# Reordering ScalarE's evacuations and table load and VectorE's low parts in a decoder layer on eight cores

## Chip, cores and metric

The kernel runs on one Trainium2 chip, as one program on 8 cores without communication: each core computes 64 of the 512 tokens' outputs. The metric is the device time of the slowest core in microseconds (us). TensorE (PE) multiplies, ScalarE (ACT) and VectorE (DVE) do the elementwise work, GpSimd (POOL) a little at the start, and SyncE (SP) issues nearly all DMAs.

## The reference

One layer of a decoder with three post-norm blocks, in fp32:

```python
x = layer_norm(ALPHA * x + mix, ln1_g, ln1_b)        # mix: 4 forgetting, 4 differential, 8 dilated heads, @ w_o
x = layer_norm(ALPHA * x + memory_cross_attention(x, mem, w_mq, w_mkv, w_mo), ln2_g, ln2_b)
x = layer_norm(ALPHA * x + conv_glu_ffn(x, w_up, conv_w, conv_b, w_down), ln3_g, ln3_b)

def conv_glu_ffn(x, w_up, conv_w, conv_b, w_down):
    u = causal_depthwise_conv3(x @ w_up, conv_w) + conv_b
    g, val = split(u, 2)
    return (gelu(g) * val) @ w_down
```

Sizes: 512 tokens, width 1024, 16 heads of 64, memory of 256 tokens with 4 heads of 256, inner width 2816.

## The kernel before, in words

**Stream of strips.** All weights come as 130 strips of 128 x 1024 fp32 (0.5 MB) in the order in which PE uses them: keys, values, queries (24 strips), then `wo`, `mq`, `mk`, `mv`, `mo` (8 each), then groups of four `up` strips with two `down` strips between them, three groups late. SP loads them in that order (`load`, L567) into 13 slots of a ring, later 21 slots. A load waits until its slot's last user has made the low part of its strip (or, for strips used unsplit, until PE has used it), and all later loads queue behind it.

**Splitting.** Most strips are multiplied in three passes of a faster fp32 form: a high part (`round_strip` on ACT, L1142, into `w_hi`, `w_hi_more` or `w_hi_last`), a low part that is strip minus high part (`split_low` on DVE, L1457, into `w_lo`, ...), and products hi*hi, hi*lo, lo*hi. Four, later six and eight places hold the parts; a rounding waits for `split_used`, PE's count of finished strips, until its place is free. The steps are written in program order on each engine, so an instruction that waits holds back all behind it on its engine.

**The places of the change.** (1) Self-attention runs in 16 slots (`HALVES`), each with half of a strip of the second value and key group (strips 16 to 23) on PE and the softmax steps of a head. At slot 7 the values are complete (`split_used` 20) and their four PSUM banks are evacuated by `keep_values(1)`: token tiles 0 and 2 by ACT (L1153), 1 and 3 by DVE. The key strips of slots 8 to 15 reuse the banks; the first one waits for tile 0. In the same slot ACT rounds strip 23 (`GROUP_B + PARTS + 3`), which waits for `split_used` 20 too, and copies the probabilities (`keep_probs`, L1226). (2) Memory attention: for each pair of heads g, PE makes eight columns of probabilities times memory (`weigh_memory(g, f)`, L983) in three PSUM banks in turn; ACT rounds each to `weighted_hi` (L1327), DVE makes `weighted_lo` (`low_weighted`, L1754), and that frees the bank. `memory_values` (L999) multiplies them with the `mv` strips, `project("mo", ...)` (L736) follows, then the second norm. (3) The second norm: `find_rstd(1, NQ)` (ACT Ln and Exp, L1275 and L1276), DVE's scaling, transposes, `round_pair` (`in_hi`, L1287). Then eleven groups i of the gated MLP: PE multiplies four `up` strips (`up(i, q)`, L1067); after q = 1 of the next group it turns the result (`turn_up(i)`, L1076), for which ACT must have evacuated it (`keep_up(i)`, L1382). ACT rounds strips eight ahead (`round_ahead`), computes the first taps (L1391) and gelu (L1400), DVE makes low parts, the other taps and the gate. From group 3 on, `down` (L1096) takes two strips per group. ACT's Ln and Exp use one table set and gelu another; the set is changed by hand (L1420).

Of the kernel before, what the change touches and what calls it, by code (L numbers as in the profile page):

```python
# [47 lines left out]
KT = D // P  # L48
# [60 lines left out]
def split_index(kind, n):  # L109
    return SPLIT_OF[UNIT_AT[kind, n]]  # L110
# [4 lines left out]
FIRST_WO, FIRST_MV, FIRST_MO = [split_index(kind, 0) for kind in ("wo", "mv", "mo")]  # L115
FIRST_UP = sum(1 for u in SPLIT_UNITS if u < UNIT_AT["up", 0])
# [96 lines left out]
def taken_up(s):  # L213

    if s < 6 or is_diff(s):
        return [s]
    return [s, s + 1] if s % 2 == 0 else []
# [22 lines left out]
HALVES = 2 * (N_EARLY - GROUP_B)  # L240


def score_step(slot):

    if slot < STEPS_A:
        return slot
    return slot - 2 if STEPS_A <= slot - 2 < HEADS else None


def turn_step(slot):  # L250

    if 0 <= slot - 2 < STEPS_A:
        return slot - 2
    return slot - 4 if STEPS_A <= slot - 4 < HEADS else None
# [28 lines left out]
def build_layer(nc, stream, x_window, x_query, mem_rows, mem_cols, params, tables, last_norm, gate_sums, out):  # L283
# [8 lines left out]
    with ctx:  # L292
# [256 lines left out]
        def col(c, n=1):  # L549
            return cols[:, c:c + n]  # L550
# [578 lines left out]
        def _(act):  # L1129
# [8 lines left out]
            def round_strip(n):  # L1138
                u = SPLIT_UNITS[n]
                act.wait_ge(slot_loaded[SLOT[u]], 16 * LOADS[u])  # L1140
                part_free_wait(act, n)
                act.activation(part(True, n), slot(u), ACT.Copy).then_inc(part_hi, 1)  # L1142
# [7 lines left out]
            def keep_values(g):  # L1150
                act.wait_ge(split_used, VALUES_END[g])
                for tok in (0, 2):
                    act.activation(v_tok[:, tok, 512 * g:512 * (g + 1)], ps[:, tok, :], ACT.Copy)\  # L1153
                        .then_inc(v_evac_act, 1)
# [60 lines left out]
            def exps(s):  # L1215
                for m in MAPS_OF[s]:
                    act.wait_ge(scored, m + 1)
                    row = prob[:, m % 4, :]
                    act.activation(row, row, ACT.Exp, bias=neg_max[:, m:m + 1], scale=-1.0,  # L1219
                                   accum_out=den[:, m:m + 1]).then_inc(exp_done, 1)  # L1220
# [8 lines left out]
            def square(p):  # L1229
                act.wait_ge(o_evac, RMS_PAIRS[p] + 1)  # L1230
                act.activation(sq[:, p, :], act_t[:, 2 + p, :], ACT.Square).then_inc(squared, 1)

            def find_rms(p):
                act.wait_ge(rms_summed, p + 1)
                act.wait_ge(ones_made, 4)
                act.activation(sq[:, p, :], ps[:, 6, 0:NQ], ACT.Ln, scale=1.0 / HD, bias=eps[:, :])\
                    .then_inc(rms_scaled, 1)
                act.wait_ge(rms_scaled, 2 * p + 1)
                act.activation(sq[:, p, :], sq[:, p, :], ACT.Exp, scale=-0.5).then_inc(rms_scaled, 1)

            for slot_n in range(HALVES):
                if slot_n >= 1 and score_step(slot_n - 1) is not None:
                    for t in taken_up(score_step(slot_n - 1)):
                        exps(t)
                s = turn_step(slot_n)
                if s is not None and s >= 3 and (s - 3) // 2 in RMS_PAIRS and s % 2 == 1:
                    square(RMS_PAIRS.index((s - 3) // 2))
                if s in RMS_STEPS:
                    find_rms(RMS_STEPS.index(s))
                if slot_n % 2 == 1 and slot_n < HALVES:  # L1250
                    round_strip(GROUP_B + PARTS + slot_n // 2)
                    if slot_n >= HALVES // 2:
                        keep_keys(slot_n // 2)
                    elif slot_n == HALVES // 2 - 1:
                        keep_values(1)
                if s is not None:
                    keep_probs(s)
            round_strip(FIRST_WO + 4)
# [14 lines left out]
            def find_rstd(n, rows):  # L1273
                act.wait_ge(ln_var[n], 1)
                chain(act.activation(ln_var_col[0:rows, :], mean_var[0:rows, 1:2], ACT.Ln, bias=eps[0:rows, :]))  # L1275
                ins = act.activation(rstd_col[0:rows, :], ln_var_col[0:rows, :], ACT.Exp, scale=-0.5)  # L1276
                if n > 0:
                    ins.then_inc(ln_rstd, 1)
                    return
                chain(ins)  # L1280

                act.activation(rstd_diag[:, :], ident[0:NQ, 0:NQ], ACT.Copy, scale=rstd_col[:, :]).then_inc(ln_scale, 1)
# [83 lines left out]
            for n in range(FIRST_UP, FIRST_UP + 5):  # L1366
                round_strip(n)
            find_rstd(1, NQ)
            for c in range(4):
                round_pair(1, c)  # L1370
            for n in range(FIRST_UP + 5, FIRST_UP + LATE_PARTS):
# [5 lines left out]
            def keep_up(i):  # L1377
                act.wait_ge(split_used, SPLIT_OF[UNIT_AT["up", 4 * i + 3]] + 1)
                if i >= 2:
                    act.wait_ge(up_turned, i - 1)  # L1380

                act.activation(up_out[:, i % 2, :], ps[0:NQ, UP_BANKS[i % 2], :], ACT.Copy,  # L1382
                               scale=cols[0:NQ, COL_VALID:COL_VALID + 1]).then_inc(up_evac, 1)

            def first_taps(i, g):

                if i >= 2:
                    act.wait_ge(gelu_done if g == 0 else gate_made, i - 1)
                act.wait_ge(up_turned, i + 1)
                for j in (2 * g, 2 * g + 1):  # L1390
                    ins = act.activation(conv[:, i % 2, j, :],  # L1391
                                         ps[:, UP_T_BANKS[g][i % 2], j % 2 * NQ + HALO:(j % 2 + 1) * NQ], ACT.Identity,
                                         bias=col(COL_CONV_B + 4 * i + j), scale=col(COL_TAP[2] + 4 * i + j))
                ins.then_inc(last_taps, 1)
# [7 lines left out]
            def round_ahead(kind, j):  # L1402

                if is_native(kind, j):
                    return
                n = SPLIT_OF[UNIT_AT[kind, j]] + LATE_PARTS
                if n < N_SPLIT:
                    round_strip(n)

            for i in range(GROUPS):  # L1410
                round_ahead("up", 4 * i)
                if i >= 1:
                    first_taps(i - 1, 0)
                round_ahead("up", 4 * i + 1)
                if i >= 1:
                    first_taps(i - 1, 1)
                round_ahead("up", 4 * i + 2)
                keep_up(i)
                if i == 0:
                    act.preload_act_table_set("gelu_apprx_tanh_and_others")  # L1420
                round_ahead("up", 4 * i + 3)
                if i >= 1:
                    gelus(i - 1)
# [11 lines left out]
        def _(vec):  # L1435
# [17 lines left out]
            def split_low(n):  # L1453
                u = SPLIT_UNITS[n]
                vec.wait_ge(part_hi, n + 1)
                part_free_wait(vec, n)
                vec.tensor_tensor(part(False, n), slot(u), part(True, n).bitcast(F32), ALU.subtract)\  # L1457
                    .then_inc(part_lo_vec, 1)
# [71 lines left out]
            def keep_values(g):  # L1530
                vec.wait_ge(split_used, VALUES_END[g])
                for tok in (1, 3):
                    vec.tensor_copy(v_tok[:, tok, 512 * g:512 * (g + 1)], ps[:, tok, :]).then_inc(v_evac_vec, 1)
# [217 lines left out]
            def low_weighted(g, f):  # L1751
                use = KT * g + f
                vec.wait_ge(weighted_hi_done, use + 1)
                vec.tensor_tensor(weighted_lo[:, f, :], ps[:, MEMO_BANKS[use % len(MEMO_BANKS)], 0:2 * NQ],  # L1754
                                  weighted_hi[:, f, :].bitcast(F32), ALU.subtract).then_inc(weighted_lo_done, 1)

            def low_values(g):

                ks = slice(4 * g, 4 * g + 4)
                vec.wait_ge(mv_hi_done, g + 1)  # L1760
                vec.tensor_tensor(in_lo[:, ks, 0:NQ], ps[:, MV_T_BANKS[g], 0:4 * NQ].rearrange("p (k q) -> p k q", k=4),
                                  in_hi[:, ks, 0:NQ].bitcast(F32), ALU.subtract).then_inc(mv_lo_done, 1)

            def split_lows(first, end):
                for n in range(first, end):
                    split_low(n)
# [11 lines left out]
                    find_max(1)  # L1778
            divide(1)
            keep_turned(1)  # L1780
            split_lows(FIRST_MV + 5, FIRST_MO + 2)
            for f in range(KT):
                low_weighted(1, f)
            low_values(0)
            split_lows(FIRST_MO + 2, FIRST_UP)
            low_values(1)

            split_lows(FIRST_UP, FIRST_UP + 5)
# [202 lines left out]
```

## Time and profile before

| | |
|---|---|
| Runs | 327.17 us median of 3 (326.86 to 327.19) |
| Profiled execution | 327.32 us, span 325.4 us on the slowest core |
| Spans of the cores | 323.1 to 325.4 us |
| PE busy | 307.8 us (95%) |
| DVE, ACT busy | 205.6 us (63%), 171.8 us (53%) |
| DMA | 74.89 MB, mean 230 GB/s; busy all the time from 203 to 305 us |

Times in the rows are microseconds from the span's start. Matmuls are pipelined: the next starts before the modelled end of the one before, so starts are compared, not ends. Idle time of an engine matters only where PE waits for it.

### The profile page before, as it was taken

The numbers are of one execution on the slowest core, as the hardware profiler recorded it, in microseconds if no ns is written. First come the engines' busy times: TensorE is split into PE (matmuls) and PEld (weight loads), VectorE is DVE, ScalarE is ACT, GpSimd is POOL, SyncE is SP. The second block draws the span as 40 slices with busy tenths as digits, with TensorE's granted clock in tenths as the row PEclk, the third lists the DMA queues.
The fourth block names the chain that finished last, engine by engine and source line by source line (L and its number), as shares of the span: only waits on it lengthen the run. The fifth ranks groups of instructions, "written<-read, shape, count | busy, mean of one in ns | idle before, by whom it ended". The sixth has DMA issues, their size and how long they took to land.

```text
span 325.4 us, 4770 instructions; the slowest of 8 cores (323.1 to 325.4 us)
## 1 busy us (share of the span) xinstructions
PE 307.8 (95%) x1725; PEld 211.1 (65%) x1725; DVE 205.6 (63%) x422; ACT 171.8 (53%) x311; POOL 24.0 (7%) x21
## 2 busy tenths in 40 slices
PE   6799999999998999998999999899898999999991
PEld 5587788666776877665369999776565555555530
DVE  2751144596959468796014447778799998886243
ACT  3743122585456245560125557574499977776350
POOL 0039812300000000000000000000000000000000
PEclk9599999999999999999999999999999999999998
DMA  6999976298100032377999970999999999999401
GB/s 168 321 279 365 326 266 197 68 285 293 66 0 0 2 129 67 129 251 234 311 333 328 350 265 1 323 306 333 335 333 354 303 331 335 345 341 313 183 1 32
DMA packets 21157, 74.89 MB, mean 230 GB/s; under 512 B 2373, under 2 KB 2501, under 8 KB 20813
## 3 DMA queue, kind: packets, MB, share of 16 engines
q1 hardware_dynamic: 20538, 71.30, 66.9%
q10 hardware_dynamic: 597, 3.30, 3.3%
q8 instruction: 13, 0.21, 0.3%
q14 instruction: 9, 0.07, 0.1%
HBM read 74.32 MB, written 0.27 MB: 229 GB/s over the span
## 4 chain that ended last, share of the span: by engine, by line
PE 83%; DVE 6%; ACT 4%; issue 3%; DMA 2%; SPq 0%; ACTq 0%; DVEq 0%
PE ps L1067 15%; PE ps L675 15%; PE ps L693 12%; PE ps L736 10%; PE ps L1096 6%; PE ps L939 4%; PE ps L867 4%; PE ps L999 3%; PE ps L774 2%; PE ps L950 2%; DMA x_raw<-x_window 2%; PE ps L983 2%; DVE w_lo L1457 2%; PE ps L814 2%; PE ps L789 1%
## 5 line engine op out<-in xcount | busy, mean ns | idle before, releaser
L1142 ACT ACTIVATE w_hi<-ring 128x1024 fp32r<-128x1024 f32 x51 | 53.5, 1061 | 33.8 <-PE ps L675 12.7
L1457 DVE TENSOR_TENSOR w_lo<-ring,w_hi 128x1024 fp32r<-128x1024 f32 x45 | 54.3, 1230 | 10.7 <-ACT w_hi L1142 9.7
L675 PE MATMUL ps<-x_hi,w_hi 128*128 128x512 f32 x64 | 27.1, 424 | 4.6 <-DVE x_lo L1475 3.5
L675 PE MATMUL ps<-x_hi,w_lo 128*128 128x512 f32 x64 | 26.0, 406 | 0.0
L675 PE MATMUL ps<-x_lo,w_hi 128*128 128x512 f32 x64 | 26.0, 406 | 0.0
L693 PE MATMUL ps<-w_hi,x_hi 128*128 128x512 f32 x64 | 25.9, 404 | 0.0
L693 PE MATMUL ps<-w_hi,x_lo 128*128 128x512 f32 x64 | 25.0, 391 | 0.0
L693 PE MATMUL ps<-w_lo,x_hi 128*128 128x512 f32 x64 | 25.0, 390 | 0.0
L1219 ACT ACTIVATE prob_rows<-prob_rows,neg_max 66x512 f32<-66x512 f32 x20 | 14.3, 717 | 13.7 <-DVE neg_max L1579 13.7
L1508 DVE TENSOR_TENSOR k_lo<-ps,k_hi 128x512 fp32r<-128x512 f32 x8 | 5.5, 691 | 25.3 <-ACT k_hi L1148 25.3
L1391 ACT ACTIVATE bias_rows<-ps,cols 128x64 f32<-128x64 f32 x44 | 15.0, 403 | 11.3 <-PE ps L1076 11.3
L675 PEld LDWEIGHTS ps<-x_hi,w_hi 128*128 128x128 f32 x64 | 12.7, 198 | 10.3 <-DVE x_lo L1475 3.6
L1067 PE MATMUL ps<-w_hi,in_hi 128*66 128x512 f32 x44 | 17.8, 404 | 0.4 <-ACT in_hi L1287 0.4
L1579 DVE CUSTOM_DVE_ANT_0 prob_rows<-ps,bias_rows 66x512 f32<-66x512 f32 x20 | 13.0, 684 | 7.5 <-issue 7.1
L1067 PE MATMUL ps<-w_hi,in_lo 128*66 128x512 f32 x44 | 17.3, 393 | 0.0
L1067 PE MATMUL ps<-w_lo,in_hi 128*66 128x512 f32 x44 | 17.3, 392 | 0.0
L614 POOL TENSOR_TENSOR w_lo<-ring,w_hi 128x1024 fp32r<-128x1024 f32 x6 | 14.3, 2398 | 18.1 <-ACT w_hi L1142 18.1
L1809 DVE SCALAR_TENSOR_TENSOR bias_rows<-ps,cols,bias_rows 128x64 f32<-128x64 f32 x44 | 10.3, 277 | 8.1 <-ACT bias_rows L1391 8.1
L1457 DVE TENSOR_TENSOR w_lo_more<-ring,w_hi_more 128x1024 fp32r<-128x1024 f32 x11 | 13.4, 1220 | 2.9 <-ACT w_hi_more L1142 2.9
L693 PEld LDWEIGHTS ps<-w_hi,x_hi 128*128 128x128 f32 x64 | 12.0, 188 | 4.9 <-issue 2.5
L867 PE MATMUL ps<-ring,tab_rows 128*68 128x512 f32 x32 | 14.2, 593 | 0.5 <-DVE tab_rows L1698 0.5
L1457 DVE TENSOR_TENSOR w_lo_last<-ring,w_hi_last 128x1024 fp32r<-128x1024 f32 x11 | 13.4, 1220 | 2.0 <-ACT w_hi_last L1142 1.8
(246 smaller groups left out, 664.2 us busy)
## 6 DMA issues: line engine op xcount, KB each, us to landing
ring<-stream SPq DMA_DIRECT2D x97, 512.0 KB, 10.5
extra<-stream SPq DMA_DIRECT2D x19, 512.0 KB, 11.6
prob_rows<-stream SPq DMA_DIRECT2D x6, 512.0 KB, 11.4
forget_rows<-stream SPq DMA_DIRECT2D x6, 512.0 KB, 13.2
x_raw<-x_window SPq DMA_DIRECT2D x8, 256.0 KB, 7.9
ring<-stream SPq DMA_DIRECT2D x4, 256.0 KB, 7.2
mem_t<-mem_cols ACTq DMA_DIRECT2D x1, 1024.0 KB, 10.7
mem_tok<-mem_rows ACTq DMA_DIRECT2D x1, 1024.0 KB, 15.3
```

The costliest lines, as they stand in the source:

```text
L614: pool.tensor_tensor(part(False, n), slot(u), part(True, n).bitcast(F32), ALU.subtract).then_inc(part_lo_pool, 1)
L675: mm = pe.matmul(ps[:, bank, :], w[:, rows], x[:, k, :], start=(k == 0 and t == 0), stop=(k == KT - 1 and t == 2))
L693: mm = pe.matmul(ps[:, tok, :], x[:, 2 * q + k, ts], w[:, cs], start=(q == 0 and k == 0 and t == 0), stop=(q == 3 and k == 1 and t == 2))
L736: mm = pe.matmul(ps[0:width, banks[h], :], x[:, n, 0:width], w[:, cs], start=(n == 0 and t == 0 and fresh), stop=(n == KT - 1 and t == 2))
L867: mm = pe.matmul(ps[0:NX, MQ_BANKS[h], :], x1[:, n, :], slot(u)[:, 512 * h:512 * (h + 1)], start=(n == 0), stop=(n == KT - 1))
L939: mm = pe.matmul(ps[:, MEMQ_BANKS[j % 2], h * NQ:h * NQ + WIDE], slot(u)[:, c:c + P], act_flat[:, f * NQ:f * NQ + WIDE], start=(k == 0), s ...
L1067: mm = pe.matmul(ps[0:NQ, UP_BANKS[i % 2], :], x[:, k, 0:NQ], w[:, cs], start=(k == 0 and t == 0), stop=(k == KT - 1 and t == 2))
L1096: mm = pe.matmul(ps[OWN * h:OWN * (h + 1), DOWN_BANK, :], gated[:, i, :], slot(u)[:, 512 * h:512 * (h + 1)], start=False, stop=(i == FT - ...
L1142: act.activation(part(True, n), slot(u), ACT.Copy).then_inc(part_hi, 1)
L1219: act.activation(row, row, ACT.Exp, bias=neg_max[:, m:m + 1], scale=-1.0, accum_out=den[:, m:m + 1]).then_inc(exp_done, 1)
L1391: ins = act.activation(conv[:, i % 2, j, :], ps[:, UP_T_BANKS[g][i % 2], j % 2 * NQ + HALO:(j % 2 + 1) * NQ], ACT.Identity, bias=col(COL_C ...
L1457: vec.tensor_tensor(part(False, n), slot(u), part(True, n).bitcast(F32), ALU.subtract)\
```

## The change

In slot 7 ACT copies its values (`keep_values(1)`) ahead of rounding strip 23, not behind it. DVE, behind the second softmax of the memory attention, makes the low parts of the `mv` strips 5 to 7 alone, then those of the eight `weighted` columns, and the low parts of `mo` 0 and `mo` 1 come behind them. ACT evacuates up group 0 one rounding earlier, and loads gelu's table set right behind the Exp of the second norm, not behind that evacuation. No computation is added or taken away.

```diff
@@ ACT, slots of self-attention
-                if slot_n % 2 == 1 and slot_n < HALVES:
+                if slot_n == HALVES // 2 - 1:
+                    keep_values(1)
+                if slot_n % 2 == 1:
                     round_strip(GROUP_B + PARTS + slot_n // 2)
                     if slot_n >= HALVES // 2:
                         keep_keys(slot_n // 2)
-                    elif slot_n == HALVES // 2 - 1:
-                        keep_values(1)
@@ ACT, second norm
             find_rstd(1, NQ)
+            act.preload_act_table_set("gelu_apprx_tanh_and_others")
             for c in range(4):
                 round_pair(1, c)
@@ ACT, groups of the MLP
                 round_ahead("up", 4 * i + 1)
                 if i >= 1:
                     first_taps(i - 1, 1)
+                if i == 0:
+                    keep_up(i)
                 round_ahead("up", 4 * i + 2)
-                keep_up(i)
-                if i == 0:
-                    act.preload_act_table_set("gelu_apprx_tanh_and_others")
+                if i >= 1:
+                    keep_up(i)
                 round_ahead("up", 4 * i + 3)
@@ DVE, memory attention
             keep_turned(1)
-            split_lows(FIRST_MV + 5, FIRST_MO + 2)
+            split_lows(FIRST_MV + 5, FIRST_MV + KT)
             for f in range(KT):
                 low_weighted(1, f)
+            split_low(FIRST_MO)
             low_values(0)
-            split_lows(FIRST_MO + 2, FIRST_UP)
+            split_lows(FIRST_MO + 1, FIRST_UP)
             low_values(1)
```

## Rows read from the trace of the kernel before

**Rows 1.** Chain that ended last, shares of the span by engine.
```profile
PE 83%; DVE 6%; ACT 4%; issue 3%; DMA 2%; SPq 0%; ACTq 0%; DVEq 0%
```

**Rows 2.** Stretches: length, busy PE, PEld, DVE, ACT, POOL, granted clock, DMA share, GB/s.
```profile
240.00:318.00 78.00, 76.96 (x361) 38.77 (x360) 59.66 (x134) 56.68 (x101) 0.00 (x0) 1.00 0.83 280
305.00:306.00 1.00, 1.00 (x5) 0.60 (x6) 0.00 (x0) 0.00 (x0) 0.00 (x0) 1.00 0.13 53
```

**Rows 3.** Timeline of PE at three places: start, us, operation, [idle before <- releaser].
```profile
103.82 0.43 PE L789 MATMUL ps<-ident,prob_rows 66*128 66x66 f32 x4 [0.21 <-DVE prob_rows L1594]
105.39 0.47 PE L675 MATMUL ps<-x_hi,w_hi 128*128 128x512 f32 x1 [1.14 <-ACT v_tok L1153]
...
108.29 0.69 PE L814 MATMUL ps<-prob_t,v_tok 128*64 128x66 f32 x16
...
202.71 1.51 PE L983 MATMUL ps<-forget_rows,mem_tok 128*128 128x132 f32 x12
205.59 0.72 PE L983 MATMUL ps<-forget_rows,mem_tok 128*128 128x132 f32 x4 [1.36 <-DVE weighted L1754]
...
239.69 0.40 PE L1067 MATMUL ps<-w_hi_more,in_lo 128*66 128x512 f32 x1
240.16 0.47 PE L1076 MATMUL ps<-ident,tab_rows 66*128 66x66 f32 x4
...
245.76 0.39 PE L1067 MATMUL ps<-w_hi,in_lo 128*66 128x512 f32 x1
247.12 0.46 PE L1076 MATMUL ps<-ident,tab_rows 66*128 66x66 f32 x4 [0.97 <-ACT tab_rows L1382]
```

**Rows 4.** Timeline of ACT, slot 7.
```profile
103.71 1.06 ACT L1142 ACTIVATE w_hi<-ring 128x1024 fp32r<-128x1024 f32 x1 [0.66 <-PE ps L693]
104.67 1.06 ACT L1153 ACTIVATE v_tok<-ps 128x512 f32<-128x512 f32 x2
105.63 0.39 ACT L1226 ACTIVATE prob_t<-ps 128x264 f32<-128x264 f32 x1
```

**Rows 5.** Timeline of DVE, first and second pass of the memory columns.
```profile
192.80 0.29 DVE L1754 TENSOR_TENSOR weighted<-ps,weighted 128x132 fp32r<-128x132 f32 x1 [0.33 <-ACT weighted L1327]
...
200.70 4.63 DVE L1457 TENSOR_TENSOR w_lo<-ring,w_hi 128x1024 fp32r<-128x1024 f32 x4
```

**Rows 6.** Timeline of ACT, first column of the second pass.
```profile
203.36 0.28 ACT L1327 ACTIVATE weighted<-ps 128x132 fp32r<-128x132 f32 x1 [0.72 <-PE ps L983]
```

**Rows 7.** Timeline of PE: first pass, first matmul on `mo`, last strip.
```profile
191.84 1.51 PE L983 MATMUL ps<-forget_rows,mem_tok 128*128 128x132 f32 x12
...
214.79 0.40 PE L736 MATMUL ps<-w_hi,in_hi 128*66 128x512 f32 x1
...
317.42 1.03 PE L1096 MATMUL ps<-ring,mem_q_flat 128*64 128x512 f32 x4
```

**Rows 8.** Chain that ended last, in order of time: start, us, what; before the second norm.
```profile
217.99 8.35 PE ps L736 x36
```

**Rows 9.** Timeline of ACT, second norm and first groups of the MLP.
```profile
227.66 0.20 ACT L1276 ACTIVATE den<-den 66x1 f32<-66x1 f32 x1
229.96 0.31 ACT L1287 ACTIVATE in_hi<-tab_rows 128x132 fp32r<-128x132 f32 x1 [2.10 <-DVE tab_rows L1700]
...
238.49 1.05 ACT L1142 ACTIVATE w_hi_more<-ring 128x1024 fp32r<-128x1024 f32 x1
239.44 0.67 ACT L1382 ACTIVATE tab_rows<-ps,cols 66x512 f32<-66x512 f32 x1
240.13 1.28 ACT L1420 ACT_TABLE_LOAD   x1
241.42 1.06 ACT L1142 ACTIVATE w_hi_last<-extra 128x1024 fp32r<-128x1024 f32 x1
...
246.39 0.68 ACT L1382 ACTIVATE tab_rows<-ps,cols 66x512 f32<-66x512 f32 x1
246.96 1.06 ACT L1142 ACTIVATE w_hi<-forget_rows 128x1024 fp32r<-128x1024 f32 x1
```

## The prediction, before the result was known

> **What bounds the kernel now.** I read the chain of waits first: PE holds 83% of the span [rows 1], and from 100 us on nearly every piece of it is PE. The table of stretches confirms it: in 240 to 318 us PE is busy 76.96 of 78 us at a granted clock of 1.00, the upper level (2.4 GHz) [rows 2]. So an edit on ACT or DVE is worth only the idle time of PE that it removes, and only if nothing else holds PE at the same place. The third view is therefore the timeline of PE around the three places that the diff touches. Each has one gap: 1.14 us ended by ACT's value copy, 1.36 us ended by a DVE low part of `weighted`, and 0.97 us ended by ACT's evacuation of the up projection, with a smaller delay one group earlier [rows 3]. The timelines of ACT and DVE there say what they did just before.
>
> **Part A, values ahead of a rounding (slot 7).** Key unit 4 reuses bank 0 and may start once ACT has copied token tile 0 out of it. ACT comes free for both instructions at the same moment (both wait for `split_used` 20): it rounds the strip at 103.71 and copies at 104.67; PE's first matmul starts at 105.39, 0.72 after the copy's start [rows 3, 4]. Exchanged, the copy starts at 103.71 and PE at 103.71 + 0.72 = 104.43. PE's transposes of that slot start at 103.82 and take a few tenths, so PE is there by about 104.1 and ACT stays what ends the wait, only earlier. Gain 105.39 - 104.43 = 0.96 us. What the exchange pushes back is the rounding of strip 23, by the two copies (0.96, from 104.67 to 105.63). PE multiplies that strip in slots 14 and 15, seven slots on, each with twelve matmuls of 0.23 us, so nobody waits for it here. The third in ACT's queue, the copy of the probabilities, still starts at 105.63 since the sum ahead of it is the same; it ends at 106.02, and PE wants it for the weighing that starts at 108.29 now, 107.33 after [rows 3, 4]. Cover 1.3 us. If it were gone, A would be worth less by what is lacking. A loss is excluded, as no queue gets longer. Bounds 0.8 to 1.0; I take 0.96, the direct difference.
>
> **Part B, memory columns ahead of two strips (198 to 209 us).** DVE splits five strips in a row after the second softmax; four of them are the row of 4.63 us from 200.70, so DVE is free at about 205.3, whereas the first `weighted` column was rounded by ACT at 203.36 already [rows 5, 6]. PE uses three banks in turn: it starts the three first products at 202.71 and the fourth at 205.59, when the first low part has cleared its bank [rows 3]. The change leaves three strips ahead of the columns (mv 5 to 7), and these end two steps of 1.14 us earlier, at about 202.97. DVE then waits for ACT, not ACT's output for DVE. The first pass over the same loop shows the pace without strips in the way: PE starts at 191.84, DVE's first low part starts at 192.80, 0.96 later, and takes 0.29 [rows 5, 7]. So the first bank is clear at 202.71 + 0.96 + 0.29 = 203.96; three products take 1.51 us [rows 3], so PE is through at about 204.2. The fourth starts at 204.2 in place of 205.59: 1.4 us. The handover from DVE to PE adds a tenth or two, which bounds it below at 1.2; the later columns, which also came in a cluster, could give 0.2 more, so above at 1.6. I take 1.4.
> What B moves back: the low part of `mo` 0 goes behind the eight columns. They follow PE's pace of 0.45 us each, so the last is done near 207.7, mo 0 near 208.9 (before: 204.2), then `low_values(0)`, then mo 1 near 210.4. PE's first matmul on mo 0 is at 214.79 now [rows 7], 213.4 after: cover 4.5 us; mo 1 comes one unit (six matmuls, 1.4 us) later, with 4.4 us. The seven lows from mo 1 on close up without gaps at 1.14 us each and end near 217.2, while PE needs mo 7 after 220. SP's queue is moved too: the loads of up 9 and up 10 wait for the low parts of mo 0 and mo 1, and every later load queues behind them on SP. If every later landing slid by the whole 4.7 us, the stream that ends between 305 and 306 us [rows 2] would end at 310.7; PE takes the last strip at 317.42 now [rows 7], about 313.7 after. So it is hidden by 3 us even then; and I expect no slide, as six loads (each 0.5 MB, near 1.6 us at the rate of the stream) are still under way when up 9 is asked for. Cost taken: nothing; bound 0.5, if a rounding on ACT waits for its strip. Between the end of B and the second norm the chain is PE without a gap (36 matmuls in 8.35 us as its last piece [rows 8]), so the 1.4 us reaches the norm.
>
> **Part C, evacuation of up group 0 and gelu's table.** (1) The table load leaves the busy stretch. It starts at 240.13 and the next rounding at 241.42; without it that rounding would follow the evacuation (239.44 plus 0.57, the step from 246.39 to 246.96) at 240.01. ACT's queue gets 1.41 us shorter [rows 9]. Its new place is behind the Exp of the second norm (227.66 to 227.86); ACT is idle there for 2.10 us until 229.96 [rows 9]. The load of 1.28 us fits with 0.8 us to spare: cost nothing; if the cover were gone, what it lacks goes on the path, since `in_hi` holds PE. (2) The evacuation comes one rounding earlier, 238.49 in place of 239.44. PE's transposes follow it by 0.72 (239.44 to 240.16), so would be allowed at 239.2; PE itself comes at 239.69 + 0.23 = 239.92, the usual step being 8.35 / 36 [rows 8]. Gain 240.16 - 239.92 = 0.24 us [rows 3, 9]. (3) One group later, the evacuation starts at 246.39 and the transposes at 247.12, against 245.76 + 0.23 = 245.99 by PE's pace: a stall of 1.13 us [rows 3, 9]. ACT has no gap from 241.42 to there, so the shorter queue brings the evacuation to 244.98 and allows PE at 245.71. PE, itself 0.24 earlier, arrives at 245.75. The stall goes whole, but with 0.04 us to spare, so this term has the widest bounds: 0.9 to 1.13. C together: 1.37 us, bounds 1.1 to 1.4. Late next is DVE, whose queue of low parts and taps is longer than a group of PE; but strips are split some eight units ahead, and from group 3 on the down matmuls make PE's group longer again.
> The Trainium skill ("ScalarE: Activation LUTs", What ACT_TABLE_LOAD costs) speaks against (1): about 1283 ns for the load plus about 1380 ns for a drain, 2.66 us for each switch of sets. By it the load would outlast the idle time at its new place by 0.6 us. The trace has the same load, 1.28 us, with ACT's next instruction at its end and only 0.12 us ahead of it [rows 9]; I go by the trace.
>
> **Sum.** 0.96 + 1.4 + 1.37 = 3.73 us. The three are in series on PE, and PE's work between them is fixed, so they add up; the order on the engines is that of the program, so I expect the same of all cores. The profiled execution took 327.32 us (span 325.4 and 1.9 around it), so 323.6; it lies 0.15 above the median of the runs, which makes 323.5 us, 1.1% faster. All bounds at their best: 4.0 (323.2); at their worst: 0.8 + 1.2 + 1.1 - 0.5 = 2.6 (324.6).
>
> **Rivals.** R1, ACT stays late in group 1. The spare time is 0.04 us; if the copies that PE's own shift brings closer cost ACT some tenths, or the low part of a strip arrives late, most of the 1.13 us stays: 324.4. Against: ACT's queue has nothing new in it. R2, the table load stalls ACT for longer than its row says, because behind an Exp the engine empties first. If that doubles the 1.28 us, the load ends at 227.86 + 2.56 = 230.42, `in_hi` comes 0.5 us late and PE with it: 324.0. The 0.12 us ahead of the load at 240.13 speak against it [rows 9]. The Trainium skill's figure of the section named would make it 324.1. R3, B's wait is replaced: three banks and a round trip PE, ACT, DVE, PE that holds each later product, or mo's lows come late: 1 us less, 324.5. The first pass speaks against it. R4, on the other side: with the gaps gone PE has no pause from 104 us on, and the granted clock falls in part of the run. Its price: 3.73 us of gain are lost once 214 us of PE work run 1.7% slower, beyond that the kernel gets slower (at 3% less clock, 6.4 - 3.7: 329.9). Against: the clock was 1.00 in 240 to 318 us at 99% busy. R5, the change does not do what it says, for instance the same semaphore is reached in the same order: no change, 327.2. The diff does exchange the instructions in each queue, so this is small.
>
> **How the numbers follow.** Forecast 0.72, R1 0.09, R2 0.05, R3 0.07, R4 0.03, R5 0.04. The likeliest case gives 323.5; 322.9 to 324.7 holds it with R1 to R3 and, below, a scatter of a few tenths in the slowest core and twice the upper surplus of B. R4 and R5 stay outside. About 0.2% (0.65 us) is what can be told from no change: faster 0.93, same 0.04, slower 0.03.
>
> **What would show each step.** A: PE's gap before key unit 4 falls from 1.14 to about 0.2 us, still ended by the value copy. B: the gap of 1.36 us is gone, DVE waits for ACT before the first column, mo 0's low part starts right behind the last. C: the table load stands between the Exp and the first `in_hi` with `in_hi` no later after the Exp than now, and no gap ahead of either transposes. The stretch behind 255 us is as long as before and only starts 3.7 us earlier. Wrong would be: a new wait of PE on a `mo` strip or of ACT on a DMA behind 210 us, or a clock below 1.00 behind 24 us.

## The result and the profile after

| | before | changed |
|---|---|---|
| First comparison, median | 327.18 us (4 runs) | 323.62 us (4 runs, 323.05 to 323.94) |
| Ratio | | 0.9869 (95% interval 0.9842 to 0.9896) |
| Profiled execution | 327.32 us, span 325.4 | 323.64 us, span 321.7 |
| Spans of the cores | 323.1 to 325.4 us | 319.5 to 321.7 us |

The sign and the places were as forecast, the size was not quite: 323.5 us was forecast with 322.9 to 324.7 as range. The medians give 323.62, but the ratio, which weighs all runs (one of before at 329.96 among them), gives 0.9869 x 327.17 = 322.88 us, just below the lower end. So the question is where the terms of the sum were too small, and what moves a comparison of this kernel by a microsecond. Some executions, of the kernel before as of others, take some per cent longer with a lower granted clock on one die; ratios and medians are of the rest.

The chain that ended last, by engine, answers to [rows 1]; ACT's share has gone from 4 to 1%, PE's has risen:

```profile
PE 88%; DVE 5%; DMA 3%; issue 2%; ACT 1%; SPq 1%; DVEq 0%; ACTq 0%
```

PE's timeline after (core 3; of the lines of before, those behind L1368 have moved by one to three lines) answers to [rows 3]:

```profile
104.29 0.43 PE L789 MATMUL ps<-ident,prob_rows 66*128 66x66 f32 x4 [0.21 <-DVE prob_rows L1596]
104.86 0.47 PE L675 MATMUL ps<-x_hi,w_hi 128*128 128x512 f32 x1
...
202.16 2.03 PE L983 MATMUL ps<-forget_rows,mem_tok 128*128 128x132 f32 x16
204.03 0.41 PE L874 MATMUL ps<-ident,bias_rows 66*128 66x66 f32 x4
...
237.52 0.40 PE L1067 MATMUL ps<-w_hi_more,in_lo 128*66 128x512 f32 x1
237.77 0.42 PE L1076 MATMUL ps<-ident,tab_rows 66*128 66x66 f32 x4
...
243.31 0.39 PE L1067 MATMUL ps<-w_hi,in_lo 128*66 128x512 f32 x1
243.57 0.47 PE L1076 MATMUL ps<-ident,tab_rows 66*128 66x66 f32 x4
```

None of the three idle times is left; the four products of the memory columns run as one group of 16 matmuls. ACT and DVE in the same places, answering to [rows 4, 5, 9]:

```profile
104.12 1.08 ACT L1153 ACTIVATE v_tok<-ps 128x512 f32<-128x512 f32 x2 [0.59 <-PE ps L693]
105.09 1.06 ACT L1142 ACTIVATE w_hi<-ring 128x1024 fp32r<-128x1024 f32 x1
...
225.75 1.28 ACT L1369 ACT_TABLE_LOAD   x1
227.83 0.31 ACT L1287 ACTIVATE in_hi<-tab_rows 128x132 fp32r<-128x132 f32 x1 [0.80 <-DVE tab_rows L1702]
...
236.36 0.67 ACT L1383 ACTIVATE tab_rows<-ps,cols 66x512 f32<-66x512 f32 x1
242.82 0.70 ACT L1383 ACTIVATE tab_rows<-ps,cols 66x512 f32<-66x512 f32 x1
```

```profile
200.17 2.35 DVE L1459 TENSOR_TENSOR w_lo<-ring,w_hi 128x1024 fp32r<-128x1024 f32 x2
203.12 0.30 DVE L1756 TENSOR_TENSOR weighted<-ps,weighted 128x132 fp32r<-128x132 f32 x1 [0.60 <-ACT weighted L1327]
...
206.92 1.22 DVE L1459 TENSOR_TENSOR w_lo<-ring,w_hi 128x1024 fp32r<-128x1024 f32 x1
208.05 0.43 DVE L1763 TENSOR_TENSOR in_lo<-ps,in_hi 128x264 fp32r<-128x264 f32 x1
```

The table load stands in ACT's idle time and 0.80 us of that is left; DVE waits for ACT ahead of the first column, and the low part of mo 0 follows the last column at once.

**A ruler that the start of a core can't disturb.** The cores do not reach slot 7 at the same time: in the profiled executions its transposes start between 101.55 and 105.44 us, by core and run, and the slowest core is the one that is there last, or within 0.1 us of it. What delays a core before slot 7 was not followed. A difference of spans between two kernels therefore holds up to some microseconds of chance. Distances between two starts on PE behind that point hold none of it; in every kernel but e8 they agree over the eight cores within 0.11 us. I measured six that join end to end, median of eight cores:

| Stretch of PE, start to start, us | before | changed | e1, A alone | e2, B alone | e3, C alone |
|---|---|---|---|---|---|
| A: slot 7's transposes to key unit 4 | 1.57 | 0.56 | 0.57 | 1.57 | 1.57 |
| key unit 4 to first product of the second pass | 97.32 | 97.33 | 97.32 | 97.29 | 97.28 |
| B: first product to second residual matmul (L1029) | 5.60 | 4.03 | 5.62 | 4.04 | 5.62 |
| second residual matmul to first up matmul | 22.01 | 22.02 | 22.00 | 22.01 | 22.00 |
| C: first up to first down matmul | 25.79 | 24.31 | 25.77 | 25.79 | 24.35 |
| first down matmul to the last swap (L1124) | 63.34 | 63.35 | 63.34 | 63.34 | 63.34 |

By it the change is worth 1.01 + 1.57 + 1.48 = 4.06 us, where the forecast summed to 3.73. Taken from the 327.17 us of before, 4.06 us give 323.11 us.

### The profile page after: what moved, and what is told of

Its sections match the earlier page's. It is cut to its first block, busy times and chain, and to the rows that moved or that the text cites. A ratio compares the mean times of both kernels' runs of the same rounds, so it can differ in the third digit from the quotient of the medians.

```text
span 321.7 us, 4770 instructions; the slowest of 8 cores (319.5 to 321.7 us)
## 1 busy us (share of the span) xinstructions
PE 307.5 (96%) x1725; PEld 211.1 (66%) x1725; DVE 205.8 (64%) x422; ACT 171.7 (53%) x311; POOL 24.0 (7%) x21
## 4 chain that ended last, share of the span: by engine, by line
PE 88%; DVE 5%; DMA 3%; issue 2%; ACT 1%; SPq 1%; DVEq 0%; ACTq 0%
PE ps L1067 19%; PE ps L675 13%; PE ps L693 11%; PE ps L736 10%; PE ps L1096 6%; PE ps L939 4%; PE ps L867 4%; PE ps L999 3%; DMA x_raw<-x_window 3%; PE ps L774 2%; PE ps L983 2%; PE ps L950 2%; PE ps L789 2%; PE ps L814 2%; PE ps L650 1%
## 5 line engine op out<-in xcount | busy, mean ns | idle before, releaser
L1459 DVE TENSOR_TENSOR w_lo<-ring,w_hi 128x1024 fp32r<-128x1024 f32 x45 | 55.1, 1243 | 10.8 <-ACT w_hi L1142 10.4
L693 PE MATMUL ps<-w_hi,x_hi 128*128 128x512 f32 x64 | 25.9, 405 | 0.0
```

The lines of the kernel that those rows point to most:

```text
L693: mm = pe.matmul(ps[:, tok, :], x[:, 2 * q + k, ts], w[:, cs], start=(q == 0 and k == 0 and t == 0), stop=(q == 3 and k == 1 and t == 2))
```

## Experiments

**Are there three separate gaps, and what is each worth (e1 to e4)?** The theory is that three gaps lie in series on PE. The rival is that one part alone is swallowed by a later gap. The distances expected for e1 to e4 were read from the trace of the changed kernel; open was whether each part shows them alone.

e1, A alone:

```diff
-                if slot_n % 2 == 1 and slot_n < HALVES:
+                if slot_n == HALVES // 2 - 1:
+                    keep_values(1)
+                if slot_n % 2 == 1:
                     round_strip(GROUP_B + PARTS + slot_n // 2)
                     if slot_n >= HALVES // 2:
                         keep_keys(slot_n // 2)
-                    elif slot_n == HALVES // 2 - 1:
-                        keep_values(1)
```

> Part A alone: in slot 7 ACT copies its values ahead of rounding strip 23, all else as before. Theory (three gaps in series on PE, each worth what the trace shows): from the start of slot 7's transposes (L789) to the first matmul of key unit 4 (L675) PE takes 0.57 us in place of 1.57, the stretches of B and C stay at 5.60 and 25.79 us, and the time falls by 1.0 us, to about 326.2. Rival (the three parts help each other, so that one alone is absorbed by a later gap): the first distance shrinks, but a later one grows by as much, no change of the time, 327.2.

Measured: ratio 0.9972 (0.9944 to 0.9999); A 0.57 us, B and C as before (5.62 and 25.77).

e2, B alone:

```diff
-            split_lows(FIRST_MV + 5, FIRST_MO + 2)
+            split_lows(FIRST_MV + 5, FIRST_MV + KT)
             for f in range(KT):
                 low_weighted(1, f)
+            split_low(FIRST_MO)
             low_values(0)
-            split_lows(FIRST_MO + 2, FIRST_UP)
+            split_lows(FIRST_MO + 1, FIRST_UP)
```

> Part B alone: on DVE the low parts of mo 0 and mo 1 go behind those of the eight memory columns. Theory: from the first product of the second pass (L983) to the second residual matmul (L1029) PE takes 4.03 us in place of 5.60, so 1.57 us less and not the 1.4 of the prediction, because three products take 1.35 us from start to start and not 1.51; A and C stay at 1.57 and 25.79. Time about 325.6. Rival by the prediction's sum: 1.4 us, 325.8. Rival (absorbed at the norm): 327.2.

Measured: ratio 0.9953 (0.9926 to 0.9979); B 4.04 us, A and C as before.

e3, C alone:

```diff
             find_rstd(1, NQ)
+            act.preload_act_table_set("gelu_apprx_tanh_and_others")
...
+                if i == 0:
+                    keep_up(i)
                 round_ahead("up", 4 * i + 2)
-                keep_up(i)
-                if i == 0:
-                    act.preload_act_table_set("gelu_apprx_tanh_and_others")
+                if i >= 1:
+                    keep_up(i)
```

> Part C alone: gelu's table load behind the Exp of the second norm and up group 0 evacuated one rounding earlier. Theory: from the first up matmul (L1067) to the first down matmul (L1096) PE takes 24.31 us in place of 25.79, 1.48 less; of that about 0.27 at the first transposes of a group and 1.13 at the second, the rest in the pace of the matmuls behind them. A and B stay at 1.57 and 5.60. Time about 325.7. Rival by the prediction's sum: 1.37 us at most.

Measured: ratio 0.9936 (0.9913 to 0.9959); C 24.35 us, A and B as before. The 1.44 us of the stretch are 0.9956 of the time, at the edge of that interval.

e4, the changed kernel in more rounds (no edit):

> The changed kernel as it is, in more rounds. Theory: 1.00 + 1.57 + 1.48 = 4.05 us less than the kernel before, so a ratio of 0.9876, about 323.1; the 0.9869 of the first comparison and the 3.56 us between its medians are both this with the scatter of the slowest core's start. Rival by the prediction's sum: 3.73 us, 0.9886, 323.5.

Measured: ratio 0.9881 (0.9835 to 0.9926), 323.60 us against 327.66.

What follows: each gap is there alone and none is swallowed; every stretch that an edit does not touch keeps its length within 0.05 us. The ratios agree with the stretches, but with intervals of 0.2 to 0.5% to either side they could not have measured a part by themselves. The experiments e5 to e9 below have one execution each, so only their stretches are read; the times were 326.20, 328.31, 326.45, 327.95 and 323.40 us.

**How do the halves of C work together (e5, e6)?** The prediction added a term for the hoisted evacuation (0.24) to one for the shorter queue (1.13).

e5, the table load alone is moved:

```diff
             find_rstd(1, NQ)
+            act.preload_act_table_set("gelu_apprx_tanh_and_others")
...
                 keep_up(i)
-                if i == 0:
-                    act.preload_act_table_set("gelu_apprx_tanh_and_others")
```

> One half of part C on the kernel before: the table load goes behind the Exp of the second norm, up group 0 is still evacuated behind the third rounding. Theory (ACT's queue decides when PE may turn group 1): the gap ahead of the first group's transposes stays at 0.50 us (start to start, usual step 0.23), that ahead of the second falls from 1.36 to about 0.23, and from the first up to the first down matmul PE takes about 24.6 us in place of 25.79. Rival (both halves are needed for the second gap): 25.5 or more.

e6, the evacuation alone is moved, with the load behind it:

```diff
+                if i == 0:
+                    keep_up(i)
+                    act.preload_act_table_set("gelu_apprx_tanh_and_others")
                 round_ahead("up", 4 * i + 2)
-                keep_up(i)
-                if i == 0:
-                    act.preload_act_table_set("gelu_apprx_tanh_and_others")
+                if i >= 1:
+                    keep_up(i)
```

> The other half of part C on the kernel before: up group 0 is evacuated one rounding earlier, with the table load still right behind it. Theory: the first gap falls to the usual 0.23 us, but ACT's queue up to the second evacuation is as long as before, so PE waits 0.27 us longer there: first to second transposes 7.23 us in place of 6.96, first up to first down matmul 25.79 as before, no gain. Rival (the terms add up, as the prediction's sum has them): 25.5 us.

Measured on C: e5 24.61 us, e6 25.77 us. PE's timeline of e5, the transposes of the first two groups:

```profile
240.36 0.46 PE L1076 MATMUL ps<-ident,tab_rows 66*128 66x66 f32 x4
246.24 0.41 PE L1076 MATMUL ps<-ident,tab_rows 66*128 66x66 f32 x4
```

and of e6:

```profile
241.08 0.41 PE L1076 MATMUL ps<-ident,tab_rows 66*128 66x66 f32 x4
248.29 0.46 PE L1076 MATMUL ps<-ident,tab_rows 66*128 66x66 f32 x4 [1.22 <-ACT tab_rows L1382]
```

The hoist alone is worth nothing: it lets PE go 0.27 us earlier into a second wait that is then 0.27 longer (7.22 us between the transposes, 6.96 before, and the idle time is 1.22 in place of 0.97). The load alone is worth 1.18 us. Together they give 1.48, because the moved load is what lets the hoist's 0.27 through. Both medians are within 0.02 us of what was expected (24.6 and 25.79), and the rival of e6, that the terms add up (25.5), falls.

**What is one strip ahead of the columns worth (e7)?**

```diff
-            split_lows(FIRST_MV + 5, FIRST_MO + 2)
+            split_lows(FIRST_MV + 5, FIRST_MO + 1)
             for f in range(KT):
                 low_weighted(1, f)
             low_values(0)
-            split_lows(FIRST_MO + 2, FIRST_UP)
+            split_lows(FIRST_MO + 1, FIRST_UP)
```

> Part B by half on the kernel before: only the low part of mo 1 goes behind the memory columns, that of mo 0 stays ahead. Theory (a strip ahead of the columns costs its 1.14 us once PE's third product is out): DVE is free for the first column 1.14 us earlier than before, the fourth product waits about 0.4 us still, and from the first product of the second pass to the second residual matmul PE takes 4.45 us (before 5.60, both moved 4.03). Rival (the wait is for ACT's rounding of the column): 4.03 as with both.

Measured: B 4.48 us. DVE and PE of e7, in that order:

```profile
201.15 3.49 DVE L1457 TENSOR_TENSOR w_lo<-ring,w_hi 128x1024 fp32r<-128x1024 f32 x3
204.56 0.74 DVE L1754 TENSOR_TENSOR weighted<-ps,weighted 128x132 fp32r<-128x132 f32 x3
```

```profile
203.14 1.51 PE L983 MATMUL ps<-forget_rows,mem_tok 128*128 128x132 f32 x12
204.90 0.72 PE L983 MATMUL ps<-forget_rows,mem_tok 128*128 128x132 f32 x4 [0.25 <-DVE weighted L1754]
```

One strip moved gives 1.12 us, a strip's whole 1.14; the second one gives the 0.45 that are left. DVE's queue was the cause, not ACT's rounding of the column, which would have given 4.03; with two strips moved, DVE waits for ACT ahead of each column.

**What cover does B use up (e8)?** In the changed kernel, the low part of mo 0 is computed three times more ahead of the real one:

```diff
                 low_weighted(1, f)
+            vec.wait_ge(part_hi, FIRST_MO + 1)
+            for _ in range(3):
+                chain(vec.tensor_tensor(part(False, FIRST_MO), slot(SPLIT_UNITS[FIRST_MO]),
+                                        part(True, FIRST_MO).bitcast(F32), ALU.subtract))
             split_low(FIRST_MO)
```

> The changed kernel with the low part of mo 0 computed three times more ahead of its real one on DVE, about 3.7 us of extra DVE work (the same values, only the last counts). It asks what cover part B uses up. Theory: the cover that counts is not the 4.5 us up to mo 0's own use but the end of DVE's queue: the low part of the second half of the values (low_values(1)) has 2.2 us, and the statistics of the second norm behind the five up strips only 0.6 us with 0.5 us of idle time ahead of them. PE waits about 1.5 us inside mo, and from the second residual matmul to the first up matmul it takes 24.6 us in place of 22.0. Rival (the prediction's cover of 4.4 us): 22.0, nothing lost. In both the loads that wait for the low part of mo 0 come later, and the last strip lands with PE still not waiting for it: first down matmul to the final swap 63.3 us.

Measured: 24.49 us from the second residual matmul to the first up matmul (17.84 became 19.53 up to the first of the 18 small warm-up matmuls ahead of the norm, 4.17 became 4.96 from there), and 63.34 from the first down matmul to the last swap. PE's timeline of e8, core 3:

```profile
220.96 0.45 PE L736 MATMUL ps<-w_hi_last,in_lo 128*66 128x512 f32 x1 [1.50 <-DVE in_lo L1763]
229.47 0.46 PE L874 MATMUL ps<-ident,bias_rows 66*128 66x66 f32 x4 [1.24 <-DVE bias_rows L1799]
230.19 0.46 PE L874 MATMUL ps<-ident,bias_rows 66*128 66x66 f32 x4 [0.26 <-DVE bias_rows L1799]
231.04 0.45 PE L1067 MATMUL ps<-w_hi,in_hi 128*66 128x512 f32 x1 [0.39 <-ACT in_hi L1287]
```

About 3.8 us more on DVE cost 2.5 us, where the prediction's cover of 4.4 us would have hidden them all. The strips' own uses were never late. Late were what stands behind them in DVE's queue: the low part of the values' second half, and the statistics of the norm. A second cost was not expected: in C this kernel took 25.6 to 25.9 us on five cores and 24.3 to 24.4 on the other three. The stretches of core 3 (columns as in [rows 2]) show it as a granted clock of 0.50, the lower level of 1.2 GHz:

```profile
230.00:232.00 2.00, 1.42 (x8) 0.93 (x9) 1.46 (x6) 0.44 (x2) 0.00 (x0) 0.98 0.97 334
232.00:234.00 2.00, 2.00 (x6) 1.10 (x5) 1.40 (x6) 0.50 (x2) 0.00 (x0) 0.50 1.07 373
234.00:236.00 2.00, 2.00 (x8) 1.10 (x7) 0.97 (x3) 1.75 (x3) 0.00 (x0) 0.67 1.02 303
236.00:238.00 2.00, 2.00 (x11) 1.12 (x9) 2.00 (x3) 2.00 (x3) 0.00 (x0) 1.00 0.85 279
```

**What does a table load cost behind the Exp (e9)?** The base is again the changed kernel:

```diff
             find_rstd(1, NQ)
+            act.preload_act_table_set("exp_and_others")
             act.preload_act_table_set("gelu_apprx_tanh_and_others")
```

> The changed kernel with a second table load (another set) ahead of gelu's behind the Exp of the second norm; nothing computed uses it. Theory by the rows: two loads take 2.56 us and little besides, from 225.75 to about 228.4, and the first rounding of in_hi, at 227.83 in the changed kernel, comes 0.5 to 0.6 us late: from the second residual matmul (L1029) to the first up matmul PE takes 22.5 to 22.6 us in place of 22.0. Rival (a second pause of 1.38 us beside each load, the Trainium skill's figure): 5.3 us for the two, 25.2 us. Open beside it: whether PE's longer pause ahead of the up matmuls again makes its clock fall on some cores; then the first up matmul to the first transposes take about 11.1 us there in place of 9.6.

Measured: 22.51 us from the second residual matmul to the first up matmul, and C 24.32 us (24.30 to 24.38 by core). ACT's timeline of e9:

```profile
224.82 0.20 ACT L1276 ACTIVATE den<-den 66x1 f32<-66x1 f32 x1
225.04 1.28 ACT L1369 ACT_TABLE_LOAD   x1
226.33 1.28 ACT L1370 ACT_TABLE_LOAD   x1
227.63 0.31 ACT L1287 ACTIVATE in_hi<-tab_rows 128x132 fp32r<-128x132 f32 x1
```

Each load takes 1.28 us and 0.01 to 0.02 us lie between; the second one costs PE 0.49 us, what sticks out of the idle time. From the first load's start to `in_hi` they are 2.59 us together. The Trainium skill ("ScalarE: Activation LUTs", What ACT_TABLE_LOAD costs) gives a total of 2.66 us for a switch, a drain included, which makes an estimate of 5.3 us for two; the measured 2.59 us decide against it here. R2 of the prediction, a load that stalls ACT for twice its row, falls too. The 0.12 us that the prediction read ahead of the load was counted from where the next rounding would have started (240.01); between the rows of the copy and of the load lie 0.02 us [rows 9]. The longer pause of PE (0.89 us ahead of the first up matmul, where it was 0.39) did not lower the clock.

e10, the changed kernel once more (no edit):

> The changed kernel again, to narrow the ratio. Theory: the sum of the three gaps as measured, 4.05 us, ratio 0.9876. Rival, the prediction's 3.73 us: 0.9886. The interval will not tell these two apart; it tells whether the time moves by what the stretches of the trace say, or by clearly more (0.985 or less) or less (0.990 or more).

Measured: ratio 0.9899 (0.9879 to 0.9919), 324.05 us (322.5 to 324.77). The distances are those of the changed kernel to 0.02 us. In this profiled execution core 5 comes to slot 7 only at 105.44 and has the longest span:

```profile
core 3: 321.8 us, clock 0.987
core 4: 320.7 us, clock 0.990
core 5: 322.9 us, clock 0.985
```

Together with e4 and the first comparison the ratio was 0.9869, 0.9881 and 0.9899 for one kernel. The 4.06 us are 0.9876. The first two intervals hold it, and the third begins just above it (its lower bound is 0.9879). The forecast's 3.73 us are 0.9886, which all three intervals hold. So the times alone do not tell 4.06 from 3.73 us; the stretches do.

## Why the prediction was off in its size

The mechanism held at all three gaps, but each term was too small: A by 0.05 us, B by 0.17, C by 0.11, together 0.33. That alone would have left the time inside the range (323.11 us against a lower end of 322.9). The rest, down to 322.88, is scatter between comparisons: by e4 and e10 the same kernel stands at 323.3 and 323.9 us (0.9881 and 0.9899 of 327.17). So the steps that failed are the size of B and the "scatter of a few tenths" in the range.

- **What bounds the kernel: as predicted.** Three gaps of PE, ended by the value copy, a `weighted` low part and the up evacuation, were the whole of it; the two long stretches between them and the last one stayed the same to 0.02 us.
- **Part A: mechanism right, 0.96 against 1.01.** PE started 0.74 us behind the copy's start, close to the 0.72 that I read. The copy itself started a little earlier: 0.17 us ahead of slot 7's transposes, where the rounding that had its place before started 0.11 ahead. The bound 0.8 to 1.0 was just too narrow. The expected sign "gap of about 0.2 us, ended by the value copy" was there only as a start-to-start distance of 0.57; the view no longer lists an idle time.
- **Part B: the term that failed most, 1.4 against 1.57.** The step was "three products take 1.51 us, so PE is through at about 204.2". The 1.51 of the row reaches to the modelled end of the last matmul; the next product starts before that. In the changed kernel a view that begins late enough to hold only the last four of the sixteen matmuls shows the fourth product's start (core 3), 1.35 us behind the first at 202.16:

```profile
203.51 0.68 PE L983 MATMUL ps<-forget_rows,mem_tok 128*128 128x132 f32 x4
```

  The first pass of the kernel before had the same step, 1.35 us from the first of the twelve matmuls at 191.84 [rows 7] to what follows them (core 6):

```profile
193.19 0.60 PE L963 MATMUL ps<-ident,forget_rows 128*66 128x128 f32 x4
```

  So the fourth product starts 1.35 us behind the first in place of 2.88, which gives 1.53; the other 0.04 us lie between its own first two matmuls. The later columns, for which I had named 0.2 us more, gave nothing: from the transposes behind the fourth product (L874) to the second residual matmul PE takes 2.17 us in both kernels. The step should have compared starts, not an end with a start.
- **Part B, what it moves back: hidden, but by less than I wrote.** I gave the cover of mo 0 (4.5 us) and of mo 1 (4.4). e8 shows that the cover is that of the tightest step behind them in DVE's queue: of its 3.8 us, 1.7 came through at `low_values(1)` (cover 2.1 us), and 2.5 in all at the norm's statistics (cover 1.3 us). The change used none of it: `low_values(1)` starts 10.14 us behind the second residual matmul before (208.31, core 6) and 10.15 after (206.19, core 3), and the two strips filled time in which DVE had waited for ACT:

```profile
218.45 0.43 DVE L1761 TENSOR_TENSOR in_lo<-ps,in_hi 128x264 fp32r<-128x264 f32 x1 [0.66 <-ACT in_hi L1337]
216.34 0.42 DVE L1763 TENSOR_TENSOR in_lo<-ps,in_hi 128x264 fp32r<-128x264 f32 x1
```

- **Part B, the loads: later, without a cost.** SP asked for the loads behind mo 0 and mo 1 only at 208.16 (core 3), where before it was 204.81 (core 6). The stream did not slow down: from 206 to 214 us it moved 292 GB/s before and 307 after (292 to 333 and 299 to 315 by core), as I expected. The second fence has that stretch before (core 6) and after (core 3), and the stream's end after:

```profile
203.71 0.49 SPq L567 DMA_DIRECT2D extra<-stream  x1
208.16 1.80 SPq L567 DMA_DIRECT2D ring<-stream  x2
```

```profile
206.00:214.00 8.00, 8.00 (x67) 7.41 (x66) 6.04 (x10) 5.11 (x10) 0.00 (x0) 1.00 1.00 292
206.00:214.00 8.00, 8.00 (x60) 6.91 (x59) 7.62 (x10) 6.01 (x9) 0.00 (x0) 1.00 1.00 307
304.00:306.00 2.00, 2.00 (x14) 1.26 (x13) 0.67 (x4) 1.29 (x4) 0.00 (x0) 1.00 0.31 125
```

  The prediction had listed a wait of ACT on a DMA behind 210 us as a sign of being wrong, and it came: ACT now waits for strips late in the MLP, up to 2.95 us on core 3 and 3.47 on core 4:

```profile
279.78 1.06 ACT L1142 ACTIVATE w_hi_last<-ring 128x1024 fp32r<-128x1024 f32 x1 [1.54 <-DMA ring<-stream]
289.00 1.06 ACT L1142 ACTIVATE w_hi<-ring 128x1024 fp32r<-128x1024 f32 x1 [2.95 <-DMA ring<-stream]
```

  PE pays nothing, as roundings run eight strips ahead: the last stretch is 63.35 us. The stream of core 3 still ends between 304 and 306 us while PE comes 4 us earlier, so this is spent cover. Such a wait stands on all eight cores of the changed kernel, on none of the kernel before, on five with B alone (1.2 to 2.5 us), on two with C alone and on one with A alone. How much of it is the later request and how much PE's shift was not separated.
- **Part C: the stalls right, 1.37 against 1.48, upper bound 1.4 too low.** The second gap lost 1.13 us as read. The first lost 0.27 in place of 0.24: before, the step into those transposes is 0.47 to 0.53 us by core, and I had the core with 0.47. The cause of the other 0.08 us is not shown: 0.06 of it lies between the second and the third transposes (median 5.88, after 5.82), but kernels without this edit vary there as well, 5.82 to 5.89 us by core before, and C alone gained 1.44 us, not 1.48. As terms of a sum the two were mislabelled (e6), though their sum holds. The spare time of 0.04 us at the second transposes was about as tight as computed: the step there is 0.23 to 0.28 us by core in the changed kernel, so R1 did not come.
- **R3, R4 and R5 did not come.** No new wait took the place of B's; the clock in 255 to 315 us stayed 1.00.
- **The range.** Its lower end was the sum of the best bounds (4.0 us) and 0.3 us of scatter. Measured are 4.06 us, above that sum, and one comparison here moves by some 0.9 us to either side (0.0027 of 327). The sum of the best bounds less 0.9 us would have set the end at 322.3. The spans of before, 323.1 to 325.4 us by core, could have warned me, had I read them as scatter of what lies ahead of slot 7.

## What to carry to other kernels

A copy that frees a bank for PE belongs ahead of roundings and splits of strips that PE needs only later, and a table load belongs where its engine waits anyway; both are found by reading what the releasing engine did just before. The cover of such a move is not the slack of the instruction moved but that of the tightest one behind it in the same queue, and a hoist is worth nothing while a later wait on the same queue stays. Measure changes near one per cent by start-to-start distances on the bounding engine, and size a gap by starts at both ends.

## What was not expected of the hardware

In e8 PE's pauses around the second norm were 1.24, 0.26 and 0.39 us, with 18 small warm-up matmuls ahead of them, and some 5 us before those a wait of 1.50 us inside mo. On five of eight cores the granted clock then went to its lower level for some 3 us in the first up matmuls, and each matmul's step went from 0.23 to 0.43 us: 1.3 to 1.6 us lost. Against the changed kernel (0.42, 0.26 and 0.39 us, no wait inside mo) the pause at the norm is 0.8 us longer and the wait inside mo is new; which of the two matters was not separated. With pauses of 0.42, 0.25 and 0.89 us (e9), 0.5 us longer in all, no core's clock fell. The three cores of e8 that were spared had the same pauses to 0.06 us (1.20 to 1.25, 0.25 and 0.39 us, 1.50 inside mo), so the pauses alone do not decide it; what does was not tried.
